# The first modulation of a two-block transformer kernel: sixteen staged weight units, two of them on TensorE, and the first norm's squares summed on TensorE

## The edit

The first sixteen units of the plan, now all modulation units, get sixteen places of their own in memory that is used later in the kernel for other data, so that none of their loads waits for a reader; the ring of five starts with unit 16. The first weight unit of `hg_v`, which stood ahead of the sixteenth modulation unit, now stands behind it. Units (0, 2, 1) and (0, 3, 1) are no longer read by VectorE: TensorE multiplies their 128x128 blocks by the columns of `c_act` directly, into four columns of the bank where the fold of the same group later writes its four, and VectorE adds the two sets with a reduction before the bias. All eight squares of the first norm are written to tiles of their own, and TensorE takes all eight (eight float32 products of 128x128 by 128x512 in place of two); GpSimd no longer adds any for this norm. These products stand in TensorE's program behind the fold of group 0 and ahead of the fold of group 1. x is loaded in two halves of 1 MB behind the first six units.

```diff
...
 RAW_SLOTS = 5
 SPLIT_SLOTS = 4
+STAGED = range(16)
+ON_TENSOR = ((0, 2, 1), (0, 3, 1))
 EPS = 1e-6
...
     heads = [u for h in range(8) for name in ("hg_f", "hg_q", "hg_g") for u in fm(name, [h])]
     values = tm("hg_v", range(2))
-    plan = ada[0][:15] + values[:1] + ada[0][15:16] + values[1:4]
+    plan = ada[0][:16] + values[:4]
     plan += mix(values[4:], ada[0][16:22]) + mix(heads, ada[0][22:40]) + fm("hg_out", range(8))
...
         conv_act, conv_vec = mark("conv_act"), mark("conv_vec")
         raw_landed = [sem(f"raw_landed{i}") for i in range(RAW_SLOTS)]
-        x_landed, cols_landed, cmp_landed, gup_landed = (sem(n) for n in ("x_landed", "cols_landed", "cmp_landed", "gup_landed"))
+        staged_landed = [sem(f"staged_landed{i}") for i in range(len(STAGED))]
+        x_landed = [sem(f"x_landed{i}") for i in range(2)]
+        cols_landed, cmp_landed, gup_landed = (sem(n) for n in ("cols_landed", "cmp_landed", "gup_landed"))
         out_stored = sem("out_stored")
...
         psum = [ctx.enter_context(nc.psum_tensor(f"bank{i}", [P, T], F32))[:, :] for i in range(8)]
+        staged = [at(f"staged{i}", 4 * KB * i, [P, UNIT]) for i in range(len(STAGED))]
+        def ring_at(u):
+            return u - len(STAGED)
+        def raw_of(u):
+            return staged[u] if u in STAGED else raw[ring_at(u) % RAW_SLOTS]
+        def landed(u):
+            if u in STAGED:
+                return staged_landed[u], 16
+            return raw_landed[ring_at(u) % RAW_SLOTS], 16 * (ring_at(u) // RAW_SLOTS + 1)
         def col(name, i=0, n=1):
...
                 while len(walk.sums) > keep:
                     l, g, a = walk.sums.pop(0)
-                    out = open_bank(mod_ring[0], "mod", l, g)
+                    begun = (l, g, 1) in ON_TENSOR
+                    out = bank("mod", l, g)[:, 4:8] if begun else open_bank(mod_ring[0], "mod", l, g)
                     w.wait_ge(*ada_added(l, g, 3))
...
                 if kind == "w":
                     walk.n += 1
+                elif index in ON_TENSOR:
+                    part_of_mod(walk.u, *index)
                 elif index[2] == 0:
...
                     walk.sums.append((index[0], index[1], index[1] % 2))
                 walk.u += 1
+            def part_of_mod(u, l, g, kp):
+                out = open_bank(mod_ring[0], "mod", l, g)
+                w.wait_ge(*landed(u))
+                w.wait_ge(*start_act("c"))
+                for i in range(4):
+                    for j in range(2):
+                        m = e.matmul(out[:, i:i + 1], staged[u][:, j * T + i * P:j * T + (i + 1) * P],
+                                     c_act[:, 2 * kp + j:2 * kp + j + 1], start=j == 0, stop=j == 1)
+                m.then_inc(filled.up("mod_part", l, g, kp), 1)
...
             while walk.u < 17:
                 step()
-                if walk.u == 12:
-                    mean_of_squares(0, 2)
+                if walk.u in (4, 8):
+                    fold()
+                if walk.u == 6:
+                    out = open_bank(S, "mean", 0, 2, 0)
+                    w.wait_ge(*constants("ones"))
+                    for k in range(KT):
+                        w.wait_ge(*norm_act("square", 0, k, 0, 2))
+                        m = e.matmul(out, mean_d[:, :], hh32[:, k, :], start=k == 0, stop=k == KT - 1)
+                    m.then_inc(filled.up("mean", 0, 2, 0), 1)
             fold()
...
                 kind, name, index, n = plan[walk.u]
                 if kind == "w":
-                    q, slot = walk.n, walk.u % RAW_SLOTS
-                    w.wait_ge(raw_landed[slot], 16 * (walk.u // RAW_SLOTS + 1))
+                    q, source = walk.n, raw_of(walk.u)
+                    w.wait_ge(*landed(walk.u))
                     if q >= SPLIT_SLOTS:
                         w.wait_ge(*filled("unit", q - SPLIT_SLOTS))
-                    e.activation(w_hi[q % SPLIT_SLOTS][:, 0:n], raw[slot][:, 0:n], ACT.Copy).then_inc(weights_hi.up(q), 1)
+                    e.activation(w_hi[q % SPLIT_SLOTS][:, 0:n], source[:, 0:n], ACT.Copy).then_inc(weights_hi.up(q), 1)
                     walk.n += 1
...
             w.wait_ge(*start_vec("lb"))
             e.activation(lb[:, :], lb[:, :], ACT.Sigmoid).then_inc(start_act.up("lb"), 1)
-            w.wait_ge(x_landed, 16)
             for k in range(KT):
-                if k >= 2:
-                    w.wait_ge(*norm_pool("sum", 0, 0, k - 2))
-                e.activation(square_slots[0][k % 2], x[:, k, :], ACT.Square).then_inc(norm_act.up("square", 0, k, 0, 2), 1)
+                w.wait_ge(x_landed[k // 4], 16)
+                e.activation(hh32[:, k, :], x[:, k, :], ACT.Square).then_inc(norm_act.up("square", 0, k, 0, 2), 1)
             inverse_rms(0, 2)
...
                     w.wait_ge(*filled("mod", l, g))
                     w.wait_ge(cols_landed, 16)
-                    e.tensor_tensor(mod[:, l, 4 * g:4 * g + 4], bank("mod", l, g)[:, 0:4], col("ada_b", 48 * l + 4 * g, 4),
-                                    ALU.add).then_inc(mod_made.up(l, g), 1)
+                    to, sums_at = mod[:, l, 4 * g:4 * g + 4], bank("mod", l, g)[:, 0:4]
+                    if (l, g, 1) in ON_TENSOR:
+                        e.tensor_reduce(to, bank("mod", l, g)[:, 0:8].rearrange("p (s i) -> p i s", i=4), AX.X,
+                                        ALU.add).then_inc(mod_made.up("sum", l, g), 1)
+                        w.wait_ge(*mod_made("sum", l, g))
+                        sums_at = to
+                    e.tensor_tensor(to, sums_at, col("ada_b", 48 * l + 4 * g, 4), ALU.add).then_inc(mod_made.up(l, g), 1)
                     emptied["mod", l, g] = mod_made(l, g)
             def step():
                 kind, name, index, n = plan[walk.u]
-                slot = walk.u % RAW_SLOTS
+                source = raw_of(walk.u)
                 if kind == "w":
                     q = walk.n
-                    w.wait_ge(raw_landed[slot], 16 * (walk.u // RAW_SLOTS + 1))
+                    w.wait_ge(*landed(walk.u))
                     w.wait_ge(*weights_hi(q))
                     hi = w_hi[q % SPLIT_SLOTS][:, 0:n]
-                    e.tensor_tensor(w_lo[q % SPLIT_SLOTS][:, 0:n], raw[slot][:, 0:n], hi.bitcast(F32),
+                    e.tensor_tensor(w_lo[q % SPLIT_SLOTS][:, 0:n], source[:, 0:n], hi.bitcast(F32),
                                     ALU.subtract).then_inc(weights_lo.up(q), 1)
...
                         fold(keep=1)
                     acc = ada_acc[g % 2][:, :]
-                    w.wait_ge(raw_landed[slot], 16 * (walk.u // RAW_SLOTS + 1))
-                    for j in range(2):
+                    quarters = () if index in ON_TENSOR else (0, 1)
+                    if quarters:
+                        w.wait_ge(*landed(walk.u))
+                    for j in quarters:
                         k = 2 * kp + j
-                        ws = raw[slot][:, j * T:(j + 1) * T]
+                        ws = source[:, j * T:(j + 1) * T]
                         if k == 0:
...
                             key = (l, g, kp) if j == 1 else (l, g, kp, "first")
                             if kp > 0 and j == 0:
-                                w.wait_ge(*ada_added(l, g, kp - 1))
+                                w.wait_ge(*ada_added(l, g, kp - 2 if (l, g, kp - 1) in ON_TENSOR else kp - 1))
                             e.scalar_tensor_tensor(out=acc, in0=ws, scalar=c_act[:, k:k + 1], in1=acc, op0=ALU.mult,
...
                         w.wait_ge(*filled("h_read", norm - 1))
                     else:
-                        w.wait_ge(x_landed, 16)
+                        w.wait_ge(x_landed[k // 4], 16)
                     e.scalar_tensor_tensor(out=hl32[:, k, tokens], in0=x[:, k, tokens], scalar=g[:, k:k + 1], in1=rstd[:, tokens],
...
                     for which in range(2 if NORMS[norm][3] else 1):
                         ssum, slot = square_sums[which], square_slots[which][k % 2]
-                        w.wait_ge(*norm_act("square", norm, k, which, 2 if norm == 0 else 0))
+                        w.wait_ge(*norm_act("square", norm, k, which, 0))
                         if k == 0:
...
             e.affine_select(out=ident[:, :], in_=ident[:, :], compare_op=ALU.not_equal, fill=1.0, base=0, pattern=[[-1, P]],
                             channel_multiplier=1).then_inc(constants.up("ident"), 1)
-            square_sums_of(0)
...
             def load_to(u1):
                 for u in range(done[0], min(u1, len(plan))):
-                    s = u % RAW_SLOTS
-                    b = u - RAW_SLOTS
-                    if b >= 0:
+                    if u not in STAGED and ring_at(u) >= RAW_SLOTS:
+                        b = u - RAW_SLOTS
                         kind, name, index, n = plan[b]
                         w.wait_ge(*(weights_lo("raw", b) if kind == "w" else ada_added(*index)))
-                    e.dma_start(raw[s][:, 0:plan[u][3]], src_of(u)).then_inc(raw_landed[s], 16)
```

(6 more changed lines are left out.)

## The computation

```python
c_act = jax.nn.silu(c)
mod = c_act @ ada_w[layer] + ada_b[layer]
sh1, sc1, g1, sh2, sc2, g2 = jnp.split(mod, 6, axis=-1)
hmix = rmsnorm(x, norm_mix[layer]) * (1.0 + sc1) + sh1
y = hgrn2_mixer(hmix, ...)          # its first step is hmix @ w_in
...
def rmsnorm(x, g):
    return x * rsqrt(mean(x * x, axis=-1) + EPS) * g
```

## Baseline

| | before |
|---|---|
| median of three runs | 2894.74 us (2894.11 to 2896.77) |
| the profiled execution | 2894.9 us, its span 2893.2 us |
| PE (TensorE) busy | 2744.3 us, 95% of the span |
| DVE (VectorE) busy | 1397.3 us, 48% |
| ACT (ScalarE) busy | 1076.8 us, 37% |
| POOL (GpSimd) busy | 210.8 us, 7% |
| PE's share of the chain that ended last | 88% |
| mean granted TensorE clock | 0.973 of full speed |
| granted clock in 40 slices of 72.3 us | 0.9 or more in 38, one in the 0.8s, one in the 0.7s |
| DVE on half a modulation unit (L1568, 128x512) | x168, mean 777 ns |
| ACT on the high part of a weight unit (L1028) | x430, mean 1032 ns |
| DVE on the low part of a weight unit (L1545) | x430, mean 1238 ns |

### Its profile

How to read it: one execution, slowest core, us unless ns; L and a number is a source line. 1 busy time by engine, 2 the same in 40 slices (tenths; PEclk the granted TensorE clock), 3 DMA queues, 4 the chain that set the end, 5 groups by cost and what they waited for, 6 DMA issues and landing times.

```text
span 2893.2 us, 32330 instructions
## 1 busy us (share of the span) xinstructions
PE 2744.3 (95%) x13194; PEld 2226.0 (77%) x13194; DVE 1397.3 (48%) x2121; ACT 1076.8 (37%) x1656; POOL 210.8 (7%) x187
## 2 busy tenths in 40 slices
PE   4999899999899999999998999989999979999998
PEld 3887788888776666788887888878877758788887
DVE  7687577763454553655435333244425344433332
ACT  3576422222455553423324233232224442423222
POOL 1000100001013332000010000000001000100000
PEclk9999999999999999999999999989999979999999
DMA  7433255563310001232331323322222203232331
GB/s 264 139 117 103 68 168 179 176 206 113 105 44 15 15 15 51 73 101 89 102 101 60 102 89 103 93 80 95 95 88 83 71 22 103 80 102 89 99 101 55
DMA packets 78548, 278.88 MB, mean 96 GB/s; under 512 B 8560, under 2 KB 10928, under 8 KB 78144
## 3 DMA queue, kind: packets, MB, share of 16 engines
q1 hardware_dynamic: 78400, 276.82, 29.6%
HBM read 274.69 MB, written 2.10 MB: 96 GB/s over the span
## 4 chain that ended last, share of the span: by engine, by line
PE 88%; DVE 6%; ACT 4%; issue 1%; DMA 1%; DVEq 0%; ACTq 0%; SPq 0%
PE bank L497 25%; PE bank L498 24%; PE bank L499 24%; PE bank L882 2%; PE bank L863 1%; PE bank L560 1%; PE bank L561 1%; PE bank L562 1%; DVE h_lo_f L1635 1%; PE bank L845 1%; DVE ada_acc L1568 1%; DVE w_lo L1545 1%; DVE nsa_probs L2009 1%; PE bank L453 1%; PE bank L687 1%
## 5 line engine op out<-in xcount | busy, mean ns | idle before, releaser
L497 PE MATMUL bank<-h_hi,w_hi 128*128 128x512 f32 (+1 forms) x2256 | 879.6, 390 | 35.4 <-DVE h_lo L1645 24.8
L498 PE MATMUL bank<-h_lo,w_hi 128*128 128x512 f32 (+1 forms) x2256 | 869.1, 385 | 0.0
L499 PE MATMUL bank<-h_hi,w_lo 128*128 128x512 f32 (+1 forms) x2256 | 869.0, 385 | 0.0
L1545 DVE TENSOR_TENSOR w_lo<-raw,w_hi 128x1024 fp32r<-128x1024 f32 (+2 forms) x430 | 526.3, 1238 | 525.3 <-ACT w_hi L1028 525.1
L1028 ACT ACTIVATE w_hi<-raw 128x1024 fp32r<-128x1024 f32 (+2 forms) x430 | 435.0, 1032 | 405.2 <-PE bank L499 352.3
L497 PEld LDWEIGHTS bank<-h_hi,w_hi 128*128 128x128 f32 x2256 | 429.9, 191 | 124.0 <-DVE h_lo L1645 27.8
L499 PEld LDWEIGHTS bank<-h_hi,w_lo 128*128 128x128 f32 x2256 | 429.7, 190 | 84.5
L498 PEld LDWEIGHTS bank<-h_lo,w_hi 128*128 128x128 f32 x2256 | 430.3, 191 | 81.5 <-issue 0.2
L497 PE MATMUL bank<-mid_hi,w_hi 128*128 128x512 f32 (+1 forms) x792 | 294.1, 371 | 0.0
L498 PE MATMUL bank<-mid_lo,w_hi 128*128 128x512 f32 (+1 forms) x792 | 293.1, 370 | 0.0
L499 PE MATMUL bank<-mid_hi,w_lo 128*128 128x512 f32 (+1 forms) x792 | 293.1, 370 | 0.0
(11 more groups left out here) (318 smaller groups left out, 3089.0 us busy)
## 6 DMA issues: line engine op xcount, KB each, us to landing
raw<-in_ada SPq DMA_DIRECT2D x96, 512.0 KB, 4.6
raw<-in_up SPq DMA_DIRECT2D x88, 512.0 KB, 3.6
raw<-in_bup SPq DMA_DIRECT2D x88, 512.0 KB, 3.6
raw<-in_down SPq DMA_DIRECT2D x32, 512.0 KB, 4.1
raw<-in_bdown SPq DMA_DIRECT2D x32, 512.0 KB, 3.6
raw<-in_b_conv SPq DMA_DIRECT2D x24, 512.0 KB, 3.4
raw<-in_down SPq DMA_DIRECT2D x16, 384.0 KB, 3.3
raw<-in_bdown SPq DMA_DIRECT2D x16, 384.0 KB, 3.1
```

The lines of the kernel that those rows point to most:

```text
L497: e.matmul(out[:, tokens], hi[:, ws], x_hi, start=first and i == 0, stop=False)
L498: e.matmul(out[:, tokens], hi[:, ws], x_lo, start=False, stop=False)
L499: m = e.matmul(out[:, tokens], lo[:, ws], x_hi, start=False, stop=last and i == nk - 1)
L1545: e.tensor_tensor(w_lo[q % SPLIT_SLOTS][:, 0:n], raw[slot][:, 0:n], hi.bitcast(F32), ALU.subtract).then_inc(weights_lo.up(q), 1)
```

## Forecast, written ahead of the run

The prediction took TensorE to bound the whole kernel, waiting at first for the norm; its first tile would start near 33.7 us, 10.2 us earlier, less a microsecond of loss, giving 2885.5 us, 80% range 2881.5 to 2890.0.

## Measured

The kernel needs nearly the same time, 0.26% less.

The changed kernel took 2887.49 us (median of 11 runs, 2885.59 to 2891.72), the kernel before 2896.77 us in runs taken with it. The ratio is 0.9974, 95% interval 0.9965 to 0.9983: 7.5 us less, with 5 to 10 us inside the interval. The difference of the medians, 9.3 us, leans on one run: six of the eleven runs of the changed kernel took 2885.6 to 2887.5 us and five took 2890.0 to 2891.7 us, with a mean granted clock of 0.972 to 0.974 in the first group and 0.971 to 0.972 in the second. In the two profiled executions the span went from 2893.2 to 2884.0 us, 9.2 us less; the one of the changed kernel (2885.74 us) belongs to the first group.

The account below looks back on a forecast made before the run.

Parts of the forecast that it names:

- What set the start: Norm's first tile on VectorE, 43.95 us before: set by sixteen modulation units, half units 1.37 us beside GpSimd's adds, otherwise about 0.8.
- The ring's waits: VectorE's path to the first tile: 3.98 us of waiting for a unit queued behind x, to be removed by the change.
- Two units on TensorE: VectorE's path to the norm's first tile: the change takes two modulation units, 1.53 us each, from it.
- The DMA queue binds then, at about 410 GB/s: Loads before the first norm: 10.7 MB of units, x and columns, some 5.9 MB in by 17 us, last unit landing at 28.7.
- When the last unit is done: VectorE's modulation units: six done by 15 us, eight more of 1.53 us from 17.2 us, ending at about 30.3 us.
- What stands behind it: After VectorE's last unit: weight split to about 32.3 us, fold 1.84 us mostly beside it, reductions, bias and gain about 1.3.
- The squares on TensorE would hold back the second fold unless the clock rose: Main risk within faster: eight square products at 2.08 us end at 31 us, first tile near 38 us, 2889 us total.
- Nearly all of it reaches the end, less a microsecond: First tile to kernel end: products unchanged, so nearly all of the 10.2 us earlier start shows, allowing a microsecond of loss.
- The way to slower, one more throttled slice: TensorE's clock: a shifted start costs another 72 us slice in the 0.7s, about 14 us, for 2899 us; slower 0.04.

## Afterwards

### Why the prediction was right

The main cause of the gain: GpSimd's seven operations on the squares had run beside VectorE's modulation units, and its six adds doubled the half units beside them, from 0.75 to about 1.6 us, on the way to the first norm. With only the squares moved to TensorE the norm's first tile started 6.26 us earlier (37.69 us instead of 43.95); with the whole change 8.61 us earlier (35.34 us); with GpSimd's adds put back beside the changed kernel, read by nobody, 3.45 us of that were lost (38.79 us).

The prediction was 2885.5 us from 2894.74, that is 9.2 us less; measured were 2887.49 us against 2896.77, 9.3 us less by the medians, and 7.5 us, with 5 to 10 us inside the interval, by the ratio (0.9974, 0.9965 to 0.9983). The mechanism was right. That the size agrees to 0.1 us by the medians is luck: the norm's first tile came 1.6 us later than forecast, the microsecond allowed for loss was not lost, and five of the eleven runs lie some 4 to 5 us above the other six. Step by step:

- **What set the start: VectorE's units, slowed by GpSimd, and their number.** Right. The prediction put a slow half unit at 1.37 us, which is the mean of six of which two were not slowed; the slow ones took 1.56 to 1.65 us in the kernel before. Most of them are of the form with two 128x512 inputs in SBUF; with the adds put back its median was 1640 ns, without them 752 ns. The Trainium skill, SBUF — State Buffer, "Who interferes with whom", states that a VectorE instruction with two SBUF inputs contends with a GpSimd instruction that reads SBUF; by that rule, the traces agree for the adds, which read SBUF and beside which the slow operations stand. They do not for GpSimd's scaling of the first square, which reads SBUF too: the one VectorE operation wholly beside it (at 17.73 us in the kernel before) took 0.75 us. There the measurement decides.
- **The ring's waits.** The prediction named them with the two other costs, without a share, and here it was off: in the kernel before VectorE waited 0.30, 0.77 and 3.98 us for units, the last one behind x, and never for a unit after 17.73 us, so no wait for a slot stood on its path. With only the squares moved the ring of five fed VectorE at full speed without a wait; sixteen places and the new order on top of that gave 0.27 us (37.42 against 37.69 us), within the scatter of about 1 us between traces. Alone, sixteen places with the new order of units gave 2.62 us with all units on VectorE and GpSimd adding, and part of that is the split of the first weight unit, which left VectorE's path, and x in halves, by which GpSimd began its adds 3.3 us earlier. With all else of the change in place, going back to five slots cost 2.06 us, as a slot read by TensorE behind the squares came free late.
- **Two units on TensorE.** Their 3.1 us of VectorE's time were worth 2.08 us: with all sixteen on VectorE the tile started at 37.42 us, and VectorE had no wait left from 19.5 us on. The rest went into waits for the DMA, as the prediction had it. This gain needs the sixteen places: with the ring of five beside it, it was gone (37.40 us).
- **The DMA queue binds then, at about 410 GB/s.** Right in kind: every slice of 1.5 us between 7.5 and 34.5 us moved 399 to 451 GB/s, and VectorE waited for units. The Trainium skill, DMA: Bandwidth & Descriptors, "Where 436 GB/s comes from", puts the ceiling of the SBUF side at 435 GB/s; the slices lie at 92% of it or above, one of them over it. The same section puts the HBM side of a load at about 358 GB/s and says that this side binds; every one of these slices is above that, and the measurement decides.
- **When the last unit is done: this estimate was 2.5 us too early.** It said 30.3 us; VectorE ended at 32.78 us. (Eight units of 1.53 us from 17.2 us would end at 29.4 us; 30.3 is nearly the last landing, 28.7 us, and one unit more.) The estimate took the bytes ahead of a unit divided by the rate as its landing time. By 32.1 us, when the first weight unit could be copied, the queue had moved 11.9 MB (17 us at 335 GB/s and 15.1 us at 410, by the trace), but that unit ends at byte 11.2 million: 0.7 MB, or 1.6 us, of later units had moved before it had wholly landed. Another 0.5 us is the start, 5.7 MB by 17 us and not 5.9. Both show already at the first unit behind x, which was expected at 17.2 us and came at 19.36. The rest, about 0.4 us, is that two units' work (3.18 us from 29.60) stood behind the last wait and not one.
- **What stands behind it: 0.8 us too long.** Split, fold, sums, bias and gain were put at 3.4 us; from 32.78 to 35.34 us they took 2.56 us, since the split began 0.5 us after the last unit and ended at 34.53 us, just ahead of the fold (1.86 us, to 34.70), and sums, bias and gain took 0.64 us, not 1.3. The two errors leave the tile 1.6 us later than forecast (35.34, not 33.7).
- **The squares on TensorE would hold back the second fold unless the clock rose.** It rose: the eight squares' products, sixteen passes, took 8.78 us and were over by 25 us, and the weight loads between them went from 0.33 to 0.19 us at 19.7 us. (The profile's granted clock reads 1.00 over all of this stretch, so the rise is read from the durations.) But this was closer than the prediction knew: with two units not loaded, TensorE's row of squares, units and folds stood without a wait and ended last (its two units took 5.22 us where they take 4.17 in the changed kernel, as the granted clock fell sooner), and the tile gained 0.13 us instead of more than a microsecond.
- **Nearly all of it reaches the end, less a microsecond.** Nearly all reached it, and the loss did not last. The first product started 8.61 us earlier, and the microsecond of loss was there for a while: TensorE took thirteen products at 0.43 us, at a granted clock of 0.50, the low level (1.2 GHz), before it went to 0.23 us, against six before; seven more at 0.2 us are 1.4 us, and the next fold after them came 7.3 us earlier (68.92 against 76.19 us). By 298 us the difference was 8.4 us (297.6 against 306.0), at the end 9.2 us, in the two profiled executions. What gave it back was not taken apart; the granted clock of later stretches differs a little either way (0.95 before and 0.97 after from 300 to 400 us, 0.98 and 0.97 from 600 to 800 us).
- **The way to slower, one more throttled slice.** It did not come in the profiled execution: the granted clock has one slice in the 0.8s and one in the 0.7s, as before. The slower five of the eleven runs have a mean granted clock of 0.971 to 0.972 and the others 0.972 to 0.974; only one of them all was profiled.

The chain of waits after the change, from the last DMA to the rise of the clock (start us, us, what):

```profile
16.96 15.16 DMA raw<-in_hg_v
32.14 1.07 ACT w_hi L1068
33.30 1.23 DVE w_lo L1588
35.34 0.76 DVE h_lo_f L1680
...
37.78 0.76 PE bank L593
38.54 0.43 PE bank L594
...
43.23 0.42 PE bank L593
43.65 0.24 PE bank L594
```

Its first row is a load that was 15 us under way because eleven others were queued ahead of it: that is a full queue, not a slow transfer. The chain goes over the split, which ended at 34.53 us; the last fold, which waited for VectorE's last unit and through it for a DMA at 29.60 us, ended 0.17 us after it. Both ways lead back to the queue. In the kernel before, the chain at this place was VectorE's units; now it begins with a DMA.

### What to carry to other kernels

Before a stalled stage is given deeper buffers, look at the duration of single operations on the engine that sets it: a mean of 988 ns for an operation that takes 751 ns in other stretches pointed at the cause, and a cheap GpSimd job off the path was what cost 6 us on it. When such a cost is taken away, work out at once what ends next and by how much; here three limits (VectorE's work, the DMA queue, TensorE's row) lay within 2 us of each other, so each further step gave two thirds of its price or nothing. Two steps may also pay only together: on top of the moved squares (37.69 us), neither the sixteen places (37.42) nor the two units on TensorE with the ring of five (37.40) gave anything clear, and both together gave 2.35 us (35.34). Bytes over rate was too early for a landing time under this full queue: the units came about 2 us later than forecast, and 1.6 us of it were bytes of later units that moved before a unit had wholly landed.

### What the runs showed of the hardware

- GpSimd's adds slowed VectorE to about their own pace: six adds in 9.38 us, 1.56 us each, and VectorE's operation of 0.75 us took 1.64 us beside them. GpSimd paid too, but less: an add took 1.27 us with VectorE idle, and 1.53 us beside it. An operation of VectorE with a single 128x512 input, beside its column of scalars, was hit as well: 1.41 us for one of 0.48 us. GpSimd's scaling (one tile in, 1.49 us) did not slow the one operation beside it.
- With the same queue and no change to the products, the number of products at the low clock before they sped up was 6 in the kernel before and 13 in the one after; in the six kernels of the experiments it was 8 to 13. The Trainium skill, TensorE: Matmul & The Clock Gate, "What's actually happening", says that the number of cold matmuls varies between runs of one kernel; no run here repeats one kernel's trace, so what is the change's and what is chance stays open.
- The float32 products with one column (folds and the two units) took 1.86 us for eight passes at a granted clock of 0.50 and 0.95 us at 1.00. Weight loads are busy for 1.78 of the 1.86 us, and the clock matters to these products as much as to wide ones (0.43 and 0.23 us).
